# State-space stage of a two-block transformer kernel: VectorE makes the products of both units of a step in front of the masks of the next two units

## The chip, the cores and the metric

The kernel runs on one core of one Trainium2 chip. The metric is the device time of one execution in microseconds (us). Engines are named PE (TensorE; PEld is its weight load), DVE (VectorE), ACT (ScalarE), POOL (GpSimd) and SP (SyncE, which here only issues DMAs).

## The reference

The program is two blocks on 256 tokens of width 1024. The first (two layers of pooling, sparse attention and a feed-forward) is not touched. The second has a state-space branch, an attention branch and a feed-forward. The stage of this study is the state-space branch, run forwards and backwards over the sequence in chunks of 128 tokens, for 32 heads in 4 groups of 8:

```
def ssd_chunked(xh, dt, a_coef, bm, cm):
    ...
    a_cs = jnp.cumsum(a, axis=-1)
    lmat = segsum_exp(a_cs)                       # exp of differences, lower triangle
    cb = jnp.einsum('bclgn,bcsgn->bgcls', cc, bc)
    y_diag = jnp.einsum('bgcls,bgrcls,bcsgrp->bclgrp', cb, lmat, xc)
    ...
    y_off = jnp.einsum('bclgn,bcgrpn,bgrcl->bclgrp', cc, prev, jnp.exp(a_cs))
    return (y_diag + y_off).reshape(bsz, s, g * r, p)

y = y_f + y_b + d_skip.astype(jnp.float32)[:, None] * xh
```

The kernel computes it over all 256 tokens at once: for each head, a matrix of exponentials of decay differences (both directions added) is multiplied by C·B, and the product is multiplied with x.

## The kernel before

All matmuls of weights take each weight panel (1 MB) in two parts: ACT rounds it (`split_hi`, L408), DVE subtracts to get the rest (`split_lo`, L413), and PE does three matmuls a step (L418 to L420). Panels are loaded by SP, in a ring of six (`load`, L342).

The state-space stage has 16 units, two for each of 8 steps (`hu`); a unit `e` is four heads by one half (`st`) of the source tokens. Even steps here are hu = 0, 2, 4, 6; step hu has units 2hu and 2hu+1. Each unit goes through these:

- fetch (SP, L1477): two DMAs that broadcast the decay sums from `dscr` in HBM over the partitions, one "far" (512 KB) and one "near" (256 KB). Unit e uses buffer e % 4 (units 0, 1, 4, 5, ... lie in `mixf`, units 2, 3, 6, 7, ... in `arena`), so its fetch waits until PE is done with unit e - 4 (`e_used`).
- mask (DVE, `mask`, L2023 and L2024): adds the triangle masks; signals `e_mask`.
- decay (ACT, `decay`, L1806 and L1807, four times each): the exponentials; waits for `e_mask`, signals `e_exp`.
- product (DVE, `weigh2`, L2033 and L2034): adds near to far and multiplies by `cb`; waits for `e_exp`, signals `e_mul`.
- matmul (PE, L1637): eight entries, waits for `e_mul`, signals `e_used`.

Every queue is in an order written by hand. PE: in each step a weight panel, in odd steps `prepare(g + 1)`, then the two units. `prepare` makes C·B of the next group (L1606), four transposes of x, then four more (L1615) into the same bank, which wait until ACT has copied C·B out (L1789, `cb_done`). ACT, in each step:

```
nc.scalar.activation(zb[:, 2 * hu:2 * hu + 2, :], blocks2(G2(21 + hu)[:, :]), ACT.Copy).then_inc(gfree[(21 + hu) % 2], 1)
if hu < 7:
    decay(2 * hu + 2)
if hu % 2 and hu < 7:
    ...
    copies(hu // 2 + 1)
if hu < 7:
    decay(2 * hu + 3)
split_hi(act, M2, 25 + hu)
```

`copies` is the copy of C·B and of the two sets of transposes (L1789, L1791, L1793). DVE's step is the code that is changed; its `take_y` (L2042, two instructions) adds the finished y of the step before, and waits for both its units on PE. SP: per step the load of panel 26 + hu, then the fetches of units 2hu + 4 and 2hu + 5, each with its own wait.

Of the kernel before, what the change touches and what calls it, by code (L numbers as in the profile page):

```python
# [95 lines left out]
def build(nc, a, out, layers=DEPTH):  # L96
# [8 lines left out]
    with ctx:  # L105
# [304 lines left out]
        def split_lo(dve, m, k):  # L410

            dve.wait_ge(hi_done, 4 * m + k + 1)
            nc.vector.tensor_tensor(w_lo(m, k), w_raw(m, k), w_hi[slot(k)][:, :].bitcast(F32),  # L413
                                    ALU.subtract).then_inc(lo_done, 1)
# [1486 lines left out]
        def dve_second(dve):  # L1901
# [114 lines left out]
            def mask(e):  # L2016

                st = e % 2
                far, near = eb_far[e % 4][:, :, st * P:(st + 1) * P], eb_near[e % 4]
                dve.wait_ge(db_ready[e % 4], 32 * (e // 4 + 1))  # L2020
                mf, mb = [cst[:, c:c + P].unsqueeze(1).to_broadcast([P, 4, P]) for c in (C_MF, C_MB)]
                m_far, m_near = (mf, mb) if st == 0 else (mb, mf)
                nc.vector.tensor_tensor(far, far, m_far, ALU.add)  # L2023
                nc.vector.tensor_tensor(near, near, m_near, ALU.add).then_inc(e_mask, 1)  # L2024

            def weigh2(e):

                st, g = e % 2, e // 4
                if e % 4 == 0:
                    dve.wait_ge(cb_done, g + 1)  # L2030
                dve.wait_ge(e_exp, e + 1)
                own = eb_far[e % 4][:, :, st * P:(st + 1) * P]
                link(nc.vector.tensor_tensor(own, own, eb_near[e % 4], ALU.add))  # L2033
                nc.vector.tensor_tensor(eb_far[e % 4], eb_far[e % 4], cb[:, g % 2, st, :].unsqueeze(1).to_broadcast([P, 4, T]), ALU.mult)\  # L2034
                    .then_inc(e_mul, 1)

            def take_y(hu):

                dve.wait_ge(e_used, 2 * hu + 2)
                for c in range(2):  # L2040
                    b = 2 * hu + c
                    last = nc.vector.scalar_tensor_tensor(xb[:, b, :], xb[:, b, :], lc2[:, L2_DS + b:L2_DS + b + 1],  # L2042
                                                          bank[hu % 4][:, c * T:(c + 1) * T], ALU.mult, ALU.add)
                last.then_inc(y_out, 1)
# [3 lines left out]
            mask(1)  # L2048
            for hu in range(8):
                weigh2(2 * hu)  # L2050
                if hu < 7:
                    mask(2 * hu + 2)
                if 0 < hu < 7:
                    split_lo(dve, M2, 24 + hu)
                weigh2(2 * hu + 1)
                if hu < 7:
                    mask(2 * hu + 3)
                if hu:
                    dve.wait_ge(xt_mm1, (hu - 1) // 2 + 1)
                    take_y(hu - 1)  # L2060
# [207 lines left out]
        @block.vector  # L2268
        def _(dve):
            link = Chain(dve, dve_links, DVE_LINKS)  # L2270
            for kc in range(KC):

                dve.wait_ge(x_turned, kc // 2 * 2 + 2)
                nc.vector.tensor_copy(x[:, kc, :], bank[kc // 2][:, (kc % 2) * T:(kc % 2 + 1) * T]).then_inc(x_ready, 1)
            dve.wait_ge(c_loaded, 16)

            dve.wait_ge(cact_ready, 1)

            for n, pair in enumerate((0, 2, 3)):
                for half in range(2):  # L2280
                    dve_mod(dve, pair, first_sums[:, 2 * n:2 * n + 2, :], half)
                if pair == 2:
                    split_lo(dve, 0, 0)
                if pair == 0:

                    dve.wait_ge(mod_used, 4)
                    dve.sem_inc(mod_used, 2)
                    dve.sem_inc(mod_links, 6)
            dve_modc(dve, modc_ready, 1, 48, ccol[:, 2 * KC:2 * KC + 16], 3)
            nc.vector.scalar_tensor_tensor(gcol[:, 0:KC], modc[:, 8:16], 1.0, ccol[:, KC:2 * KC], ALU.add, ALU.mult).then_inc(gcol_ready, 1)  # L2290
            dve.wait_ge(gcol_ready, 1)
            split_lo(dve, 0, 1)
            for l in range(layers):
                link.layer(l)
                dve_layer(dve, l, link, l + 1 < layers)
                link.end()
            dve_second(dve)
# [90 lines left out]
```

## Time and profile before

| what | value |
|---|---|
| median of 3 runs | 1305.18 us (1305.1 to 1311.25) |
| the profiled execution's own time | 1311.03 us |
| its span (first to last instruction) | 1308.9 us |
| mean granted PE clock, share of 2.4 GHz | 0.961 |
| stage, unit 0 to unit 15 on PE | 900.68 to 980.2 us of the span |

Start times in all rows are us from the start of the span. In a timeline row the first number is the start, the second the time from the start of the first to the end of the last of its instructions; brackets name the idle time before it and who ended it. Granted clock 1.00 is 2.4 GHz, 0.50 is 1.2 GHz.

### The profile page before, as it was taken

How to read it: one execution, taken by the hardware profiler on the slowest of the kernel's cores; microseconds unless marked ns; L12 is line 12 of the kernel's file. 1: busy time of each engine (PE TensorE's matmuls, PEld its weight loads, DVE VectorE, ACT ScalarE, POOL GpSimd, SP SyncE). 2: the span in 40 equal slices, each digit the busy share in tenths (PEclk: the TensorE clock that was granted, in tenths of full speed). 3: DMA queues.
4: the chain of work that ended last, by engine and by line, in shares of the span. 5: the costliest groups of instructions: out<-in, count | busy, mean ns of one | idle time of the engine just before them, and what ended most of it. 6: DMA issues, size and time to landing. Idle time of an engine off the chain costs nothing.

```text
span 1308.9 us, 20342 instructions
## 1 busy us (share of the span) xinstructions
PE 1226.4 (94%) x8306; PEld 1109.4 (85%) x8306; DVE 935.8 (71%) x1205; ACT 608.3 (46%) x796; POOL 48.2 (4%) x54
## 2 busy tenths in 40 slices
PE   6699999999999999999999999899889999999996
PEld 5688889899889779799998998787769998788885
DVE  5788787786879885765656559887784647755665
ACT  2444335344334543444443525469775643444441
POOL 1003100000000140000000000000000000000000
PEclk7799989999998999899999999899979999999999
DMA  9753365767765432545555543244853464455540
GB/s 378 287 229 121 105 253 220 263 228 268 274 246 212 181 115 97 204 172 184 192 192 225 198 149 129 99 177 161 250 216 129 161 235 151 164 190 193 192 160 33
DMA packets 43804, 249.87 MB, mean 191 GB/s; under 512 B 4208, under 2 KB 12416, under 8 KB 15568
## 3 DMA queue, kind: packets, MB, share of 16 engines
q1 hardware_dynamic: 43280, 246.66, 51.4%
q0 software_dynamic: 448, 2.12, 0.4%
q8 instruction: 56, 0.92, 0.3%
q14 instruction: 20, 0.16, 0.0%
HBM read 247.66 MB, written 1.11 MB: 190 GB/s over the span
## 4 chain that ended last, share of the span: by engine, by line
PE 73%; DVE 15%; DMA 7%; issue 2%; ACT 2%; SPq 0%; POOL 0%; DVEq 0%; ACTq 0%
PE bank L418 15%; PE bank L419 14%; PE bank L420 14%; PE bank L735 12%; PE bank L736 6%; DMA arena<-in_modw 5%; DVE ring_w L413 4%; PE bank L821 2%; DVE macc L1073 2%; DVE arena L1987 1%; PE bank L862 1%; DVE arena L1073 1%; DMA arena<-dscr 1%; PE bank L527 1%; PE bank L534 1%
## 5 line engine op out<-in xcount | busy, mean ns | idle before, releaser
L413 DVE TENSOR_TENSOR ring_w<-raw,w_hi 128x2048 fp32r<-128x2048 f32 x170 | 389.5, 2293 | 157.0 <-ACT w_hi L408 156.5
L408 ACT ACTIVATE w_hi<-raw 128x2048 fp32r<-128x2048 f32 x170 | 324.1, 1910 | 142.6 <-PE bank L420 125.1
L735 PE MATMUL bank<-act,w_hi 128*128 128x512 f32 x768 | 280.7, 407 | 11.5 <-DVE act L1094 5.9
L418 PE MATMUL bank<-act,w_hi 128*128 128x256 f32 x800 | 239.2, 299 | 9.1 <-DVE act L1094 7.5
L419 PE MATMUL bank<-act,w_hi 128*128 128x256 f32 x800 | 231.2, 289 | 0.0
L420 PE MATMUL bank<-act,ring_w 128*128 128x256 f32 x800 | 230.7, 288 | 0.0
L736 PE MATMUL bank<-act,ring_w 128*128 128x256 f32 x768 | 217.8, 284 | 0.0
L735 PEld LDWEIGHTS bank<-act,w_hi 128*128 128x128 f32 x768 | 146.8, 191 | 50.7 <-issue 6.9
L418 PEld LDWEIGHTS bank<-act,w_hi 128*128 128x128 f32 x800 | 158.4, 198 | 19.5 <-issue 17.0
L419 PEld LDWEIGHTS bank<-act,w_hi 128*128 128x128 f32 x800 | 158.9, 199 | 0.1
L418 PE MATMUL bank<-ff_hi,w_hi 128*128 128x256 f32 (+1 forms) x560 | 157.7, 282 | 1.0 <-issue 1.0
L420 PEld LDWEIGHTS bank<-act,ring_w 128*128 128x128 f32 x800 | 158.3, 198 | 0.0
L419 PE MATMUL bank<-ff_lo,w_hi 128*128 128x256 f32 (+1 forms) x560 | 158.1, 282 | 0.0
L420 PE MATMUL bank<-ff_hi,ring_w 128*128 128x256 f32 (+1 forms) x560 | 158.1, 282 | 0.0
L736 PEld LDWEIGHTS bank<-act,ring_w 128*128 128x128 f32 x768 | 148.1, 193 | 0.5
L1028 ACT ACTIVATE arena<-bank 128x256 f32<-128x256 f32 x96 | 36.7, 383 | 160.4 <-PE bank L736 160.0
L418 PEld LDWEIGHTS bank<-ff_hi,w_hi 128*128 128x128 f32 x560 | 106.7, 191 | 2.4 <-issue 1.1
L420 PEld LDWEIGHTS bank<-ff_hi,ring_w 128*128 128x128 f32 x560 | 106.8, 191 | 0.0
L419 PEld LDWEIGHTS bank<-ff_lo,w_hi 128*128 128x128 f32 x560 | 106.8, 191 | 0.0
L1073 DVE SCALAR_TENSOR_TENSOR macc<-arena,cact,macc 128x512 f32<-128x512 f32 x105 | 78.8, 751 | 3.3
L1356 DVE TENSOR_TENSOR arena<-bank,arena 128x256 f32<-128x256 f32 x96 | 38.6, 418 | 51.4 <-ACT arena L1028 51.4
L1035 ACT ACTIVATE ff_hi<-arena 128x512 fp32r<-128x512 f32 x48 | 30.0, 626 | 63.7 <-DVE arena L1358 63.7
(332 smaller groups left out, 1927.4 us busy)
## 6 DMA issues: line engine op xcount, KB each, us to landing
raw<-in_panels SPq DMA_DIRECT2D x170, 1024.0 KB, 4.8
arena<-in_modw SPq DMA_DIRECT2D x48, 1024.0 KB, 6.9
mixf<-dscr SPq DMA_DIRECT2D x8, 512.0 KB, 4.0
arena<-dscr SPq DMA_DIRECT2D x8, 512.0 KB, 5.2
mixf<-dscr SPq DMA_DIRECT2D x8, 256.0 KB, 5.5
arena<-dscr SPq DMA_DIRECT2D x8, 256.0 KB, 6.2
arena<-in_lnr SPq DMA_DIRECT2D x1, 2048.0 KB, 10.8
cst<-in_cst SPq DMA_DIRECT2D x1, 1251.5 KB, 7.9
```

Of the source, the lines that this page charges most:

```text
L408: nc.scalar.activation(w_hi[slot(k)][:, :], w_raw(m, k), ACT.Copy).then_inc(hi_done, 1)
L413: nc.vector.tensor_tensor(w_lo(m, k), w_raw(m, k), w_hi[slot(k)][:, :].bitcast(F32), ALU.subtract).then_inc(lo_done, 1)
L418: nc.tensor.matmul(o, wh, xh, start=start, stop=False, skip_group_check=skip)
L419: nc.tensor.matmul(o, wh, xl, start=False, stop=False, skip_group_check=skip)
L420: return nc.tensor.matmul(o, wl, xh, start=False, stop=stop, skip_group_check=skip)
L735: nc.tensor.matmul(bank[4 + c][:, :], wh[:, s:s + P], act2[:, kc, :, :], start=kc == 0, stop=False)
L736: last = nc.tensor.matmul(bank[4 + c][:, 0:T], wl[:, s:s + P], act_hi[:, kc, :], start=False, stop=kc == KC - 1)
L821: mm = lambda o, w, x, first=False, last=False: nc.tensor.matmul(o, w, x, start=first, stop=last, skip_group_check=True)
L1028: nc.scalar.activation(fr[par][:, c * T:(c + 1) * T], bank[4 + c][:, T:2 * T], ACT.Copy).then_inc(ff_cross, 1)
L1035: nc.scalar.activation(ff_hi[:, par, :], fr[par], ACT.Copy).then_inc(ff_his, 1)
L1073: ins = nc.vector.scalar_tensor_tensor(o, src, c, o, ALU.mult, ALU.add)
L1356: nc.vector.tensor_tensor(fr[par][:, c * T:(c + 1) * T], bank[4 + c][:, 0:T], fr[par][:, c * T:(c + 1) * T], ALU.add).then_inc(ff_sum, 1)
```

## The change

In each step DVE makes the product of the odd unit right behind that of the even unit, then the masks of the next two units, then the split; before, the mask of the next even unit and the split stood between the two products.

```
             mask(1)
             for hu in range(8):
                 weigh2(2 * hu)
+                weigh2(2 * hu + 1)
                 if hu < 7:
                     mask(2 * hu + 2)
+                    mask(2 * hu + 3)
                 if 0 < hu < 7:
                     split_lo(dve, M2, 24 + hu)
-                weigh2(2 * hu + 1)
-                if hu < 7:
-                    mask(2 * hu + 3)
                 if hu:
                     dve.wait_ge(xt_mm1, (hu - 1) // 2 + 1)
                     take_y(hu - 1)
```

VectorE at the start of the stage, before: product 0, mask 2, product 1, mask 3, product 2, mask 4 (units 0, 1, 4 in `mixf`; 2, 3 in `arena`).

```order
L2033 TENSOR_TENSOR mixf<-mixf 128x4x128
L2034 TENSOR_TENSOR mixf<-mixf,arena 128x1024
L2023 TENSOR_TENSOR arena<-arena,cst 128x4x128
L2024 TENSOR_TENSOR arena<-arena,cst 128x512
L2033 TENSOR_TENSOR mixf<-mixf 128x4x128
L2034 TENSOR_TENSOR mixf<-mixf,arena 128x1024
L2023 TENSOR_TENSOR arena<-arena,cst 128x4x128
L2024 TENSOR_TENSOR arena<-arena,cst 128x512
L2033 TENSOR_TENSOR arena<-arena 128x4x128
L2034 TENSOR_TENSOR arena<-arena 128x1024
L2023 TENSOR_TENSOR mixf<-mixf,cst 128x4x128
L2024 TENSOR_TENSOR mixf<-mixf,cst 128x512
```

The same place in the change: products 0 and 1, masks 2 and 3, products 2 and 3.

```order
L2033 TENSOR_TENSOR mixf<-mixf 128x4x128
L2034 TENSOR_TENSOR mixf<-mixf,arena 128x1024
L2033 TENSOR_TENSOR mixf<-mixf 128x4x128
L2034 TENSOR_TENSOR mixf<-mixf,arena 128x1024
L2023 TENSOR_TENSOR arena<-arena,cst 128x4x128
L2024 TENSOR_TENSOR arena<-arena,cst 128x512
L2023 TENSOR_TENSOR arena<-arena,cst 128x4x128
L2024 TENSOR_TENSOR arena<-arena,cst 128x512
L2033 TENSOR_TENSOR arena<-arena 128x4x128
L2034 TENSOR_TENSOR arena<-arena 128x1024
L2033 TENSOR_TENSOR arena<-arena 128x4x128
L2034 TENSOR_TENSOR arena<-arena 128x1024
```

Mask 2 has moved behind product 1, and mask 4 behind product 3.

VectorE in steps 2 and 3, from mask 6 on, before: mask 6, split 26, product 5, mask 7, take_y, product 6, mask 8 (units 5 and 8 in `mixf`; 6 and 7 in `arena`).

```order
L2023 TENSOR_TENSOR arena<-arena,cst 128x4x128
L2024 TENSOR_TENSOR arena<-arena,cst 128x512
L413 TENSOR_TENSOR ring_w<-raw,w_hi 128x2048
L2033 TENSOR_TENSOR mixf<-mixf 128x4x128
L2034 TENSOR_TENSOR mixf<-mixf,arena 128x1024
L2023 TENSOR_TENSOR arena<-arena,cst 128x4x128
L2024 TENSOR_TENSOR arena<-arena,cst 128x512
L2042 SCALAR_TENSOR_TENSOR arena<-arena,bank 128x256 x2
L2033 TENSOR_TENSOR arena<-arena 128x4x128
L2034 TENSOR_TENSOR arena<-arena 128x1024
L2023 TENSOR_TENSOR mixf<-mixf,cst 128x4x128
L2024 TENSOR_TENSOR mixf<-mixf,cst 128x512
```

The same stretch in the change: masks 6 and 7, split 26, take_y, products 6 and 7, mask 8.

```order
L2023 TENSOR_TENSOR arena<-arena,cst 128x4x128
L2024 TENSOR_TENSOR arena<-arena,cst 128x512
L2023 TENSOR_TENSOR arena<-arena,cst 128x4x128
L2024 TENSOR_TENSOR arena<-arena,cst 128x512
L413 TENSOR_TENSOR ring_w<-raw,w_hi 128x2048
L2042 SCALAR_TENSOR_TENSOR arena<-arena,bank 128x256 x2
L2033 TENSOR_TENSOR arena<-arena 128x4x128
L2034 TENSOR_TENSOR arena<-arena 128x1024
L2033 TENSOR_TENSOR arena<-arena 128x4x128
L2034 TENSOR_TENSOR arena<-arena 128x1024
L2023 TENSOR_TENSOR mixf<-mixf,cst 128x4x128
L2024 TENSOR_TENSOR mixf<-mixf,cst 128x512
```

Product 5 has moved ahead of mask 6, and product 7 ahead of mask 8; split 26 stands behind both masks.

## Rows read from the trace of the kernel before

**Rows 1.** The page, part 1: busy us, share of the span, instructions.

```profile
PE 1226.4 (94%) x8306; PEld 1109.4 (85%) x8306; DVE 935.8 (71%) x1205; ACT 608.3 (46%) x796; POOL 48.2 (4%) x54
```

**Rows 2.** Windows from unit 2 to 6 to 10, and behind the stage.

```profile
core 0: us, PE busy (x) PEld busy (x) DVE busy (x) ACT busy (x) POOL busy (x), PEclk, DMA share, GB/s
...
914.31:937.24 22.93, 19.30 (x141) 16.66 (x141) 18.25 (x23) 17.53 (x39) 0.00 (x0) 0.93 0.79 230
937.24:960.63 23.39, 20.57 (x142) 17.32 (x141) 19.55 (x26) 17.54 (x39) 0.00 (x0) 0.85 0.66 225
...
992.70:1040.00 47.30, 46.33 (x362) 45.31 (x362) 24.99 (x24) 28.42 (x34) 0.00 (x0) 1.00 0.43 155
```

**Rows 3.** Waits of PE in the stage: total us, times, longest us.

```profile
PE bank L1637 <- DVE mixf L2034: 10.3, 4, 3.3
PE bank L1637 <- DVE arena L2034: 2.1, 2, 2.0
```

**Rows 4.** Timeline of DVE, steps 0 and 2.

```profile
898.49 0.69 DVE L2033 TENSOR_TENSOR mixf<-mixf 128x512 f32<-128x512 f32 x1 [4.66 <-ACT mixf L1807]
...
900.36 0.68 DVE L2023 TENSOR_TENSOR arena<-arena,cst 128x512 f32<-128x512 f32 x1
...
901.57 0.68 DVE L2033 TENSOR_TENSOR mixf<-mixf 128x512 f32<-128x512 f32 x1
...
914.73 0.87 DVE L2042 SCALAR_TENSOR_TENSOR arena<-arena,bank 128x256 f32<-128x256 f32 x2
915.52 0.69 DVE L2033 TENSOR_TENSOR mixf<-mixf 128x512 f32<-128x512 f32 x1
...
921.11 0.69 DVE L2023 TENSOR_TENSOR arena<-arena,cst 128x512 f32<-128x512 f32 x1 [3.64 <-DMA arena<-dscr]
...
922.32 2.28 DVE L413 TENSOR_TENSOR ring_w<-raw,w_hi 128x2048 fp32r<-128x2048 f32 x1
924.52 0.68 DVE L2033 TENSOR_TENSOR mixf<-mixf 128x512 f32<-128x512 f32 x1
```

**Rows 5.** Timeline of ACT: end of decay 1, decay 4, decay 8, copy of C·B.

```profile
900.77 0.39 ACT L1807 ACTIVATE mixf<-mixf,arena 128x128 f32<-128x128 f32 x1
...
909.81 0.49 ACT L1806 ACTIVATE mixf<-mixf,arena 128x256 f32<-128x256 f32 x1
...
912.29 0.39 ACT L1807 ACTIVATE mixf<-mixf,arena 128x128 f32<-128x128 f32 x1
...
932.77 0.50 ACT L1806 ACTIVATE mixf<-mixf,arena 128x256 f32<-128x256 f32 x1
...
936.00 0.60 ACT L1789 ACTIVATE arena<-bank 128x512 f32<-128x512 f32 x1 [0.37 <-PE bank L1606]
```

**Rows 6.** Timeline of PE: units 2 and 3, unit 5, transposes, units 14 and 15.

```profile
914.31 1.95 PE L1637 MATMUL bank<-arena 128*64 128x256 f32 x16
...
926.52 1.08 PE L1637 MATMUL bank<-mixf,arena 128*64 128x256 f32 x8 [3.32 <-DVE mixf L2034]
...
936.65 0.66 PE L1615 MATMUL bank<-cst,arena 128*128 128x128 f32 x4 [0.31 <-ACT arena L1789]
...
976.10 1.97 PE L1637 MATMUL bank<-arena 128*64 128x256 f32 x8 [1.97 <-DVE arena L2034]
978.25 1.97 PE L1637 MATMUL bank<-arena 128*64 128x256 f32 x8 [0.18 <-DVE arena L2034]
```

**Rows 7.** DMA: issue and us to landing of unit 7's near fetch; unit 9's.

```profile
916.82 0.43 SPq L1477 DMA_DIRECT2D arena<-dscr  x1
...
arena<-dscr SPq DMA_DIRECT2D x1, 256.0 KB, 7.3
...
mixf<-dscr SPq DMA_DIRECT2D x1, 256.0 KB, 5.8
```

**Rows 8.** Windows of low granted clock (columns as in rows 2).

```profile
903.60:906.90 3.30, 3.30 (x14) 2.18 (x15) 3.27 (x5) 3.11 (x10) 0.00 (x0) 0.50 0.56 180
927.40:930.80 3.40, 3.40 (x17) 3.27 (x16) 3.37 (x6) 3.09 (x9) 0.00 (x0) 0.52 0.72 205
```

More of the change, by code:

```diff
@@ L2050, in dve_second @@
                 weigh2(2 * hu)
+                weigh2(2 * hu + 1)
                 if hu < 7:
                     mask(2 * hu + 2)
+                    mask(2 * hu + 3)
                 if 0 < hu < 7:
                     split_lo(dve, M2, 24 + hu)
-                weigh2(2 * hu + 1)
-                if hu < 7:
-                    mask(2 * hu + 3)
                 if hu:
```

## The prediction

> **What bounds the kernel now.** I read the page first. TensorE (PE) is busy 94% of the span [rows 1], so it is the engine whose gaps count. The question is whether the state-space stage, units 0 to 15 from 898 to 980 us, has gaps, and what ends them. The windows by stage show that it has: between the starts of units 2, 6 and 10 lie 22.93 and 23.39 us, of which PE is busy 19.30 and 20.57, at a mean granted clock of 0.93 and 0.85; after the stage, 992.7 to 1040, it is busy 46.3 of 47.3 us at 1.00 [rows 2]. So time won or lost in the stage is passed on whole: nothing behind it has room to take it back.
>
> Next the waits. PE's matmuls at L1637 waited four times, 10.3 us in all, for VectorE's product L2034 on `mixf`, and twice, 2.1 us, for that on `arena` [rows 3]. The first kind is the second unit of an even step: unit 5 starts at 926.52 after a wait of 3.32 us [rows 6]. The chain of time behind it is this: units 2 and 3 finish on PE, SyncE fetches into the buffers they free, VectorE waits 3.64 us until 921.11 for mask 6, splits a panel (922.32 to 924.52), and only then makes product 5 [rows 4]. All that product 5 needed was there long before.
>
> **What the change does, part by part.** No instruction is added or removed. At each step the product of the odd unit moves ahead of the mask of the next even unit; the split moves behind both masks. Durations on VectorE, from start to next start: a product (L2033 and L2034) 1.87 us (898.49 to 900.36), a mask (L2023, L2024) 1.21 (900.36 to 901.57), a split 2.20 (922.32 to 924.52), the two take-y instructions 0.79 (914.73 to 915.52) [rows 4]. When somebody waits for it, the last instruction ends 0.08 us later. On ScalarE one decay is 2.78 us (909.81 to the end of 912.29 + 0.39, less the 0.09 by which the next overlaps), the copy of C·B 0.60, and PE's second four transposes behind it 0.66 [rows 5, 6].
>
> *Won:* product 5, 9 and 13 no longer stand behind a fetch. Product 5 can start as soon as decay 5 is done. PE then does units 4 and 5 together. These are the waits of 10.3 us of [rows 3].
>
> *Lost, first place (steps 0 and 1).* Product 1 needs decay 1, which ends at 900.77 + 0.39 = 901.16 [rows 5]. Mask 2, until now done by 901.57 in front of it, comes behind: product 1 to 903.02, mask 2 to 904.23, mask 3 to 905.44. ScalarE starts decay 2 at 904.3 and ends decay 3 at 904.3 + 2 x 2.78 = 909.9. Product 3 runs 910.0 to 911.9, mask 4, now behind it, to 913.2. Decay 4 started at 909.81 [rows 5]; it now runs 913.2 to 916.0. The copy of C·B stands behind decay 4 in ScalarE's queue, and PE's transposes wait for that copy: 916.0 + 0.6 + 0.6 puts unit 2 at 917.2, where it stood at 914.31 [rows 6]. That is +2.9 us, and PE waits some 5 us in front of those transposes.
>
> *Lost, second place (each pair of steps).* The same queue of ScalarE decides again. Mask 6 finds its data at 921.11, but mask 7 is now next, with split, take-y and products behind it, and its second fetch is issued at 916.82 and takes 7.3 us: it lands at 924.1, 7.9 us after unit 3 ended (914.31 + 1.95) [rows 6, 7]. Until now nobody waited for it. This wait is not in the trace; its bounds are that 7.9 (the two fetches together) and 6.3 (the second fetch on its own: unit 5 ends at 927.6, and the near part issued about 928.06 takes 5.8 [rows 6, 7]). I take 7.4, nearer the first, since the fetches stay close together. Then: mask 7 1.21, split 2.20, take-y 0.79, products 6 and 7 3.74, mask 8 1.29, in sum 9.23; then decay 8 2.8, copy 0.6, transposes 0.66, in sum 4.1. Until now mask 8 did not stand behind product 7, and ScalarE had room: it was 0.37 us early at the copy of 936.00 [rows 5].
>
> The units' own time before the fetch depends on the clock. At full rate two units take 1.95 us; at half rate one takes 1.97 (976.10 and 978.25) [rows 6]. In this trace the granted clock was 0.50 at 903.6 to 906.9 and about half at 927.4 to 930.8, that is 1.8 and 4.2 us after PE had begun to wait (901.76, 923.2) [rows 8]. The waits in front of the transposes will be 4 to 5 us, so I take units 2/3, 6/7 and 10/11 at half rate, 1.2 GHz: 3.9 us. A pair of steps is then 3.9 + 7.4 + 9.23 + 4.1 = 24.6 us.
>
> *Sum.* Unit 2 at 917.2, unit 6 at 941.8, unit 10 at 966.4. At the end: 966.4 + 3.9 + 7.4, mask 15 1.21, split 2.20, take-y 0.79, products 14 and 15 1.87 + 1.95: unit 15 at 985.8, where it stood at 978.25 [rows 6]. **+7.6 us.** The profiled execution took 1311.03 us (span 1308.9 and 2.1 around it), so it would become 1318.6; that execution is like the slowest of the three runs shown. Against their median, 1305.18, the sum gives **1312.8 us**.
>
> At no cost: the split now later (split 26 at 931 instead of 924) is wanted by PE for its panel only two steps on, more than 10 us later; take-y waits for nothing new; the weights' loads stand behind the fetches on SyncE and move with them, but the next is read by ScalarE only a step later. Were that cover gone, a late split would cost at most its own 2.2 us.
>
> The Trainium skill speaks against this order too: "DMA: Bandwidth & Descriptors", Rules for kernel authors, says to issue a transfer early and wait on it late with work between, and the change puts two such waits together ahead of work that needs neither. On the size of the wait the same page, Bandwidth, has 341 GB/s for a transfer of 1 MB; an estimate from that figure is 4.6 us for the 1.5 MB of two fetches, which would land the second one before mask 7 wants it. By that the sum would be about 2 to 3 us a pair lower; the trace has it landed after 7.9 us, and the measurement decides.
>
> **The rivals.**
>
> *A. Forecast (0.50):* PE's wait moves from the odd unit to the transposes, and the units behind it run at half rate. With landings of 6.8 to 7.9 us it gives +5.5 to +10: 1311 to 1315.
>
> *B. The same move at little cost (0.32).* PE keeps 2.4 GHz through these waits, or the second fetch lands sooner. At full rate a pair is 1.95 + 7.9 + 9.23 + 4.1 = 23.2; unit 15 comes at 981.4, +3.2, and its own 1.97 us and the panel behind it lose some 2 us of half rate: +1. With landings at 6.3 us it is 1.6 us less in each of three turns: -3.5. So 1302 to 1310. For it: unit 5 still ran at full rate after 3.32 us of waiting. Against it: the other waits were followed at once by half-rate units.
>
> *C. Faster (0.07).* The waits of 10.3 us vanish with the half-rate stretches behind them (3.3 + 3.4 + about 6.7 us, half of each lost: 6.7) and nothing takes their place: -10 to -17, 1288 to 1295. It decides at the C·B copy: mask 4, 8, 12 must come no more than some 0.4 us later than now, which is ScalarE's room at 936.00 [rows 5]. The rows say that mask 4 alone comes over 3 us late. The Trainium skill's "Perfetto Trace Analysis", Optimization Strategy, advises just what the change does: find the gaps on the engine that bounds and make what they wait for start sooner.
>
> *D. Much slower (0.11).* The fetches, now issued in two tight groups a pair (units 4 and 5 also end together), collide with each other and the weight loads, and masks 8 and 9 wait too; half rate covers panels that decide. Each pair at 26 to 27 us: +10 to +16, 1315 to 1321.
>
> **How the numbers follow.** About 0.5% (6.5 us) is what a measurement of this kernel can tell from none; the bounds are 1298.7 and 1311.7. Of A, three quarters lie above 1311.7, with D 0.49 slower. The rest of A and nearly all of B make 0.43 same; C and a sliver of B 0.08 faster. The likeliest case has 1311 to 1315 for its own; to leave out no more than 2 in 10 the range goes down over most of B to 1303 and up into D to 1319.
>
> **What the changed profile would show.** L1637 no longer waits for VectorE on `mixf` at units 5, 9 and 13 (right on the win). L1615 waits for ScalarE's L1789 4 to 5 us, three times, instead of 0.3. VectorE waits for a fetch at the masks twice in even steps, the second time 1 to 3 us. Decay 4 starts at 913, not 909.8; unit 2 at 917.2; units 2, 6 and 10 about 24.6 us apart, the L1637 groups behind the waits with 1.97 us for eight. If the transposes don't wait, or the pairs are under 22.9 us apart, the step that fails is the queue of ScalarE; if they are 23 us apart with full-rate units, it is the clock; if mask 7 doesn't wait, it is the landing.

## The result, and the profile after

The changed kernel took 1317.81 us (median of 5 runs, 1315.88 to 1322.76), the kernel before beside it 1306.18 (5 runs); the ratio is 1.0074, 95% interval 1.0053 to 1.0094: slower by 7 to 12 us. The forecast was +7.6 us, 1312.8, in a range of 1303 to 1319. The profiled execution took 1320.11 us, its span 1318.0 us, 9.1 over that of before. Both profiled executions lie above the median of their kernel, by 2.3 us here and by 4.8 us before (1311.03 against 1306.18).

First the waits of PE in the stage (total us, times, longest us), which answer to [rows 3]:

```profile
PE bank L1615 <- ACT arena L1789: 15.6, 3, 5.3
PE bank L1637 <- DVE arena L2034: 5.2, 1, 5.2
PE bank L1637 <- DVE mixf L2034: 1.4, 1, 1.4
```

The waits for products on `mixf`, four times and 10.3 us before, are down to one of 1.4. In their place PE waits three times, 15.6 us in all, for ScalarE's copy of C·B, for which it waited 0.9 us in the three groups before:

```profile
PE bank L1615 <- ACT arena L1789: 0.9, 3, 0.3
```

The waits of PE in the stage are 22.2 us instead of 13.3.

The timeline of PE, which answers to [rows 6]:

```profile
910.28 1.03 PE L1606 MATMUL bank<-arena 128*128 128x256 f32 x4
911.14 0.60 PE L1615 MATMUL bank<-cst,arena 128*128 128x128 f32 x4
916.88 1.11 PE L1615 MATMUL bank<-cst,arena 128*128 128x128 f32 x4 [5.14 <-ACT arena L1789]
917.93 3.45 PE L1637 MATMUL bank<-arena 128*64 128x256 f32 x16
...
927.25 1.95 PE L1637 MATMUL bank<-mixf,arena 128*64 128x256 f32 x16
...
942.63 3.05 PE L1637 MATMUL bank<-arena 128*64 128x256 f32 x16
...
967.12 3.68 PE L1637 MATMUL bank<-arena 128*64 128x256 f32 x16
...
984.45 3.75 PE L1637 MATMUL bank<-arena 128*64 128x256 f32 x16 [5.19 <-DVE arena L2034]
```

PE makes C·B at 910.28, earlier than it did before, and then stands still for 5.14 us in front of the second transposes. Units 2 and 3 start at 917.93 instead of 914.31 and take 3.45 us instead of 1.95. Units 4 and 5 run together at 927.25, as they were meant to. Units 2, 6 and 10 lie 24.70 and 24.49 us apart instead of 22.93 and 23.39, and unit 15 ends at 988.2 instead of 980.2.

The timeline of VectorE shows the two waits for fetches in step 2, and what stands behind them; it answers to [rows 4]:

```profile
925.22 0.69 DVE L2023 TENSOR_TENSOR arena<-arena,cst 128x512 f32<-128x512 f32 x1 [1.85 <-DMA arena<-dscr]
925.83 0.69 DVE L2024 TENSOR_TENSOR arena<-arena,cst 128x512 f32<-128x512 f32 x1
928.93 0.69 DVE L2023 TENSOR_TENSOR arena<-arena,cst 128x512 f32<-128x512 f32 x1 [2.41 <-DMA arena<-dscr]
929.54 0.69 DVE L2024 TENSOR_TENSOR arena<-arena,cst 128x512 f32<-128x512 f32 x1
930.14 2.29 DVE L413 TENSOR_TENSOR ring_w<-raw,w_hi 128x2048 fp32r<-128x2048 f32 x1
...
936.85 0.69 DVE L2023 TENSOR_TENSOR mixf<-mixf,cst 128x512 f32<-128x512 f32 x1
```

Mask 7 waits 2.41 us, then come split, take-y and products 6 and 7, and only at 936.85 mask 8. ScalarE's timeline takes it from there and answers to [rows 5]:

```profile
913.47 0.51 ACT L1806 ACTIVATE mixf<-mixf,arena 128x256 f32<-128x256 f32 x1 [0.94 <-DVE mixf L2024]
...
916.25 0.58 ACT L1789 ACTIVATE arena<-bank 128x512 f32<-128x512 f32 x1
...
938.18 0.51 ACT L1806 ACTIVATE mixf<-mixf,arena 128x256 f32<-128x256 f32 x1 [2.75 <-DVE mixf L2024]
...
940.96 0.57 ACT L1789 ACTIVATE arena<-bank 128x512 f32<-128x512 f32 x1
```

ScalarE sits idle for 2.75 us waiting for mask 8, while the copy that PE waits for stands right behind that decay in its queue and has had its input since 936 (C·B started at 934.98 and took 1.03 us). Last, the windows (columns as in [rows 2]): the two turns, and what is behind the stage.

```profile
917.93:942.63 24.70, 19.56 (x141) 16.23 (x140) 18.28 (x23) 17.51 (x39) 0.00 (x0) 0.91 0.67 213
942.63:967.12 24.49, 19.18 (x142) 16.11 (x141) 18.01 (x22) 17.51 (x39) 0.00 (x0) 0.92 0.65 215
...
992.70:1040.00 47.30, 47.30 (x373) 46.45 (x372) 22.34 (x19) 25.13 (x30) 0.00 (x0) 1.00 0.40 139
```

PE's busy time for the first turn is about the old one, 19.56 against 19.30, and for the second it is less, 19.18 against 20.57; the turns are longer by PE's waiting. The whole stage, before and then changed, says the same:

```profile
900.68:980.22 79.54, 66.25 (x454) 53.07 (x453) 64.59 (x79) 63.31 (x139) 0.00 (x0) 0.86 0.67 225
900.88:988.20 87.32, 65.10 (x454) 51.85 (x453) 65.48 (x79) 64.95 (x141) 0.00 (x0) 0.87 0.61 205
```

PE is busy 1.15 us less than before and waits 8.9 us more. The granted clock is as low as it was, 0.87 against 0.86: the half rate has moved to other matmuls and has not grown. Behind the stage PE is full, so nothing is taken back. Where the 9.1 us of the span are: 0.2 before unit 0, 7.8 in the stage (from the start of unit 0 to the end of unit 15 87.3 us instead of 79.5), 1.1 behind it.

### The profile page after: what moved, and what is told of

Its sections match the earlier page's. It is cut to its first block, busy times and chain, and to the rows that moved or that the text cites. A ratio compares the mean times of both kernels' runs of the same rounds, so it can differ in the third digit from the quotient of the medians.

```text
span 1318.0 us, 20342 instructions
## 1 busy us (share of the span) xinstructions
PE 1225.7 (93%) x8306; PEld 1108.6 (84%) x8306; DVE 936.8 (71%) x1205; ACT 608.2 (46%) x796; POOL 48.2 (4%) x54
## 3 DMA queue, kind: packets, MB, share of 16 engines
HBM read 247.66 MB, written 1.11 MB: 189 GB/s over the span
## 4 chain that ended last, share of the span: by engine, by line
PE 70%; DVE 16%; DMA 7%; ACT 3%; issue 3%; SPq 0%; POOL 0%; DVEq 0%; ACTq 0%
PE bank L418 14%; PE bank L419 14%; PE bank L420 14%; PE bank L735 11%; PE bank L736 6%; DMA arena<-in_modw 5%; DVE ring_w L413 4%; PE bank L821 2%; DVE macc L1073 2%; DMA arena<-dscr 2%; DVE arena L1987 1%; PE bank L862 1%; DVE arena L1073 1%; PE bank L1637 1%; PE bank L527 1%
## 5 line engine op out<-in xcount | busy, mean ns | idle before, releaser
L735 PEld LDWEIGHTS bank<-act,w_hi 128*128 128x128 f32 x768 | 146.1, 190 | 51.1 <-issue 6.9
L418 PEld LDWEIGHTS bank<-act,w_hi 128*128 128x128 f32 x800 | 155.9, 195 | 18.9 <-issue 16.8
L419 PEld LDWEIGHTS bank<-act,w_hi 128*128 128x128 f32 x800 | 156.4, 195 | 0.1
```

The costliest lines, as they stand in the source:

```text
L418: nc.tensor.matmul(o, wh, xh, start=start, stop=False, skip_group_check=skip)
L419: nc.tensor.matmul(o, wh, xl, start=False, stop=False, skip_group_check=skip)
L735: nc.tensor.matmul(bank[4 + c][:, :], wh[:, s:s + P], act2[:, kc, :, :], start=kc == 0, stop=False)
```

## The experiments

Two theories stood against each other. **Q**: what turns the change into a loss is the order of ScalarE's queue (the decay that waits for a late mask stands in front of the copy of C·B), made longer by VectorE's queue (the wait for the second fetch stands in front of the split) and by PE's half rate after its waits. **R**: the loss is in the transfers themselves, which now come in tight groups. "Stage" is from the start of unit 0 to the end of unit 15 in the profiled execution. Each ratio is to the kernel before, run beside it.

| kernel | median us | ratio to before, 95% | stage us |
|---|---|---|---|
| before | 1306.18 to 1307.62 | 1 | 79.5 |
| changed | 1317.81 | 1.0074 (1.0053 to 1.0094) | 87.3 |
| changed, copies first | 1301.38; again 1300.03 | 0.9949 (0.9936 to 0.9962); 0.9939 (0.9921 to 0.9957) | 70.8; 70.3 |
| changed, split between masks | 1310.16 | 1.0022 (1.0008 to 1.0035) | 79.3 |
| before, products early in steps 2, 4, 6 | 1306.79 | 0.9986 (0.9970 to 1.0002) | 74.3 |
| changed, extra matmuls | 1313.19; 1313.82 | 1.0041 (1.0023 to 1.0058); 1.0052 (1.0032 to 1.0073) | 85.0; 84.3 |
| before, copies first | 1309.47 | 1.0016 (0.9997 to 1.0034) | 78.5 |
| before, change in steps 0 and 1 | 1313.06 | 1.0048 (1.0026 to 1.0070) | 83.1 |
| before, change in odd steps | 1310.96 | 1.0020 (1.0007 to 1.0032) | 79.3 |
| everything that helped, in one | 1303.70 | 0.9970 (0.9953 to 0.9987) | 71.1 |
| changed, copies first and split between masks | 1299.27 | 0.9932 (0.9915 to 0.9949) | 70.9 |

### ScalarE's copies in front of the decay

```
                 if hu % 2 and hu < 7:
                     ...
                     copies(hu // 2 + 1)
+                if hu < 7:
+                    decay(2 * hu + 2)
```

The lines with + stood in front of that block. 

> The changed kernel, with ScalarE's order altered in odd steps: the copies of C·B and of the transposes stand in front of the decay of the next even unit, not behind it. Theory (ScalarE's queue behind the late mask holds the copy of C·B): PE's wait at the second transposes, 5.1 to 5.3 us three times now, falls under 1 us, the units behind run at full rate, and units 2, 6 and 10 lie under 21 us apart instead of 24.7 and 24.5; time 12 to 18 us under the changed kernel, 1300 to 1306. Rival (what costs is DMA: the fetches issued in tight groups and the wait of mask 7): the pairs stay near 24 us, and the time stays within 4 us of 1318.

Measured: 1301.38 us, 16 us under the changed kernel and under the kernel before as well (0.9949). The waits of PE in its stage:

```profile
PE bank L1637 <- DVE arena L2034: 6.3, 1, 6.3
PE bank L1615 <- ACT arena L1789: 3.6, 3, 1.3
PE bank L1637 <- DVE mixf L2034: 2.0, 2, 1.4
```

And its PE timeline:

```profile
912.42 0.66 PE L1615 MATMUL bank<-cst,arena 128*128 128x128 f32 x4 [1.33 <-ACT arena L1789]
913.01 1.95 PE L1637 MATMUL bank<-arena 128*64 128x256 f32 x16
...
930.94 0.66 PE L1615 MATMUL bank<-cst,arena 128*128 128x128 f32 x4 [0.91 <-ACT arena L1789]
931.53 1.95 PE L1637 MATMUL bank<-arena 128*64 128x256 f32 x16
...
951.19 1.95 PE L1637 MATMUL bank<-arena 128*64 128x256 f32 x16
```

The turns are 18.5 and 19.7 us, the waits at the transposes 0.9 to 1.3 us (I had put "under 1"), and the units 2 to 11 run at full rate. R is out as the cause. The fetches are issued as tightly here, and in the first turn the second one is no sooner there: mask 7 starts 8.8 us after unit 3's end (913.01 + 1.95), where it was 7.55 us in the changed kernel:

```profile
923.78 0.69 DVE L2023 TENSOR_TENSOR arena<-arena,cst 128x512 f32<-128x512 f32 x1 [1.34 <-DMA arena<-dscr]
```

Still VectorE waits only 1.7 us for fetches in the whole stage, against 12.6 in the changed kernel, and the turn is 6.2 us shorter. Theory Q's first part is shown.

The window over its stage tells where the time went (columns as in [rows 2]):

```profile
900.23:971.04 70.81, 58.95 (x454) 48.43 (x453) 64.84 (x79) 63.38 (x140) 0.00 (x0) 0.96 0.74 253
```

Against the changed kernel PE waits 10.3 us less and is busy 6.2 us less. Against the kernel before it waits only 1.4 us less (11.9 against 13.3), but is busy 7.3 us less for the same matmuls, at a granted clock of 0.96 instead of 0.86. So in these two profiles most of what is gained over before is half rate that is gone, not waiting. Part of that may be the execution: in three other profiles with the old order of ScalarE (split between masks, early products, odd steps) the stage's clock is 0.91, with 62 to 64 us busy.

### The split between the two masks

```
                     mask(2 * hu + 2)
-                    mask(2 * hu + 3)
                 if 0 < hu < 7:
                     split_lo(dve, M2, 24 + hu)
+                if hu < 7:
+                    mask(2 * hu + 3)
```

> The changed kernel with the split put back in front of the second mask (products of both units, mask, split, mask). Theory: the wait of mask 7, 11 and 15 for the second fetch (2.4 to 2.65 us now) is hidden under the split of 2.2 us, so each of three turns is some 1.5 to 2.2 us shorter, and the time is 4 to 7 us under the changed kernel, 1311 to 1314; unit 2 stays at 917.9, as that loss comes from steps 0 and 1. Rival (the landing does not matter, since the decay and the copy decide): no change, 1318.

Measured: 1310.16 us, 7.7 under the changed kernel (6.8 by the ratios), a little more than expected; the stage is 8.0 us shorter. VectorE in step 2, mask 6 and mask 7:

```profile
923.46 0.69 DVE L2023 TENSOR_TENSOR arena<-arena,cst 128x512 f32<-128x512 f32 x1 [1.55 <-DMA arena<-dscr]
...
927.36 0.69 DVE L2023 TENSOR_TENSOR arena<-arena,cst 128x512 f32<-128x512 f32 x1 [0.41 <-DMA arena<-dscr]
```

Of the 2.41 us that mask 7 waited, 0.41 are left; the transfer took as long as in the changed kernel (mask 7 starts 7.5 us after unit 3's end in both), and the split filled the time. On PE the first group of transposes still waits 5.14 us, the second and third only 3.30 and 3.56 us, and behind the second wait units 6 and 7 ran at full rate:

```profile
915.41 1.12 PE L1615 MATMUL bank<-cst,arena 128*128 128x128 f32 x4 [5.14 <-ACT arena L1789]
...
938.21 0.66 PE L1615 MATMUL bank<-cst,arena 128*128 128x128 f32 x4 [3.30 <-ACT arena L1789]
938.79 1.95 PE L1637 MATMUL bank<-arena 128*64 128x256 f32 x16
```

So the queueing of work behind the second fetch is a real part of the loss, and it brings some of the half rate with it.

### The win alone: products early in steps 2, 4 and 6

```
+                early = hu in (2, 4, 6)
                 weigh2(2 * hu)
+                if early:
+                    weigh2(2 * hu + 1)
                 ...
-                weigh2(2 * hu + 1)
+                if not early:
+                    weigh2(2 * hu + 1)
```

> The kernel before, where only steps 2, 4 and 6 make the product of the odd unit early (product, product, mask, split, mask); steps 0, 1, 3, 5 and 7 keep their order. Theory: the waits of PE for the product on the mixf buffers at units 5, 9 and 13 (3.3, 2.5, 2.6 us) go, nothing comes behind a product that ScalarE's copy needs, and the time is 3 to 7 us under the kernel before, 1299 to 1303. Rival (the early product as such costs, since it moves the second mask): at or over the kernel before, 1306 or more.

Measured: 1306.79 us, ratio 0.9986 with an interval that includes 1. The stage is 5.2 us shorter in the profile, but the median is only 0.4 us under that of before, and the ratio says 1.8 us, between 3.9 less and 0.3 more. PE's waits in that stage:

```profile
PE bank L1615 <- ACT arena L1789: 5.8, 3, 2.8
PE bank L1637 <- DVE arena L2034: 4.6, 2, 4.4
PE bank L1637 <- DVE mixf L2034: 1.8, 1, 1.8
```

The waits at units 5, 9 and 13, 8.5 of the 10.3 us, are gone. But with nothing done to masks 4, 8 and 12, PE now waits up to 2.8 us for the copy of C·B: it arrives there sooner, and ScalarE's room there was 0.39 and 0.37 us in two groups and 1.63 us in the third. PE's waits in the stage are 12.2 us instead of 13.3, so nearly all that was removed has come back at other places. So most of the win that the change aimed at was never to be had with ScalarE's queue in that order. The expectation missed: 3 to 7 us was too much for the time, and its step "nothing comes behind a product that ScalarE's copy needs" overlooked that PE reaches the copy sooner.

### Extra matmuls in front of the transposes

```
+                    if st and g:
+                        free2(pe, 22 + 2 * g)
+                        for _ in range(36):
+                            nc.tensor.matmul(G2(22 + 2 * g)[:, 0:T], act_hi[:, 0, 0:P], act_hi[:, 1, :], start=True, stop=True)
                     if st:
                         pe.wait_ge(cb_done, g + 1)
```

The first form wrote to the bank of the panel just made (`21 + 2 * g`), so part of z, the input of the SiLU gate, is replaced in it. 

> The changed kernel with 36 extra matmuls on PE (256 columns each, about 4.3 us at full rate, result not used) in front of the second transposes of groups 1 to 3, where PE waits 5.1 to 5.3 us. Theory (part of the loss is the half clock that follows those waits): the transposes and the two units behind them run at 2.4 GHz, 1.95 instead of 3.05 to 3.7 us, the fetches start earlier, each turn is 1 to 2 us shorter, and the time is 4 to 7 us under the changed kernel, 1311 to 1314. Rival (the clock doesn't decide, as the landing of the second fetch is fixed by the DMA engines): no change, 1316 to 1319.

The second form leaves all results whole. 

> The experiment with 36 extra matmuls in the changed kernel, now into the PSUM bank that the next panel will overwrite, so that nothing of the result is lost. Theory and rival as there; after 1313.2 us for the first form, I expect 1310 to 1315 for this one by the theory, and 1316 to 1320 by the rival that the first form was quicker for another reason.

Measured: 1313.19 and 1313.82 us, 4.6 and 4.0 under the changed kernel, as the theory had it. The changed kernel was not run again beside them; by the ratios to before the gain is 4.3 and 2.9 us, and the intervals of the ratios (1.0023 to 1.0058, 1.0032 to 1.0073) overlap that of the changed kernel (1.0053 to 1.0094) a little, so the size is less sure than the medians make it look. The second form's PE timeline:

```profile
930.96 4.55 PE L1615 MATMUL bank<-act 128*128 128x256 f32 x36
936.86 0.66 PE L1619 MATMUL bank<-cst,arena 128*128 128x128 f32 x4 [1.36 <-ACT arena L1793]
937.45 1.95 PE L1641 MATMUL bank<-arena 128*64 128x256 f32 x16
```

(L1641 is L1637, and L1615 is the extra matmul, in that file.) The units behind take 1.95 us instead of 3.05 to 3.68, and the stage is 3.0 us shorter, although PE does more work. So some 3 to 4 us of the change's time hang on the half clock behind its waits, through the later start of the fetches. The rest stays.

### Copies first in the kernel before

The same edit of ScalarE's order, on the kernel before. 

> The kernel before, with only ScalarE's order altered in odd steps as in the first experiment: the copies in front of the decay of the next even unit. A control: if that order were a gain of its own, the gain of the first experiment would say nothing on the change. Theory: in the order of before PE reaches the transposes late, because product 5 still stands behind a fetch, and ScalarE had some room at the copy, so it gains nothing; decay 8 now stands behind PE and comes later; time 1305 to 1311, not faster than before. Rival (the order of ScalarE is a gain of its own): 1300 to 1303, and then the change is neutral or a loss even with the room made for it.

Measured: 1309.47 us, ratio 1.0016 (0.9997 to 1.0034), no gain, as the theory had it. PE still waits 12.2 us, four times, for the products on `mixf`, and ScalarE now waits for PE, 7.9 us:

```profile
PE bank L1637 <- DVE mixf L2034: 12.2, 4, 3.6
...
ACT arena L1789 <- PE bank L1606: 7.9, 3, 3.1
```

So neither edit is a gain alone: the order of VectorE is +0.7%, that of ScalarE about 0, and both together -0.5 to -0.6%.

### The change in steps 0 and 1 alone, and in odd steps alone

The condition `hu < 2` (then `hu % 2 == 1`) selects the new order; the other steps keep the old. 

> The kernel before, with the change made in steps 0 and 1 alone; steps 2 to 7 in the order of before. Theory (the first place of the loss): unit 2 starts at 917.2 to 917.9 in the span instead of 914.3, behind a wait of PE of about 5 us at the second transposes, and units 2 and 3 run at half rate; later steps take their old pace, so the time is 3 to 6 us over the kernel before, 1309 to 1313. Rival (the shift is taken up in the later steps by the waits that stand there anyway): within 1.5 us of before.

Measured: 1313.06 us, ratio 1.0048. In its profile:

```profile
917.13 1.11 PE L1615 MATMUL bank<-cst,arena 128*128 128x128 f32 x4 [5.15 <-ACT arena L1789]
918.17 3.40 PE L1637 MATMUL bank<-arena 128*64 128x256 f32 x16
```

Unit 2 starts 17.0 us after unit 0, where it was 13.6 before: +3.4, and later steps don't take it back (stage +3.6). The time is 3.4 to 9 us over before by the interval, where 3 to 6 had been expected. The first place of the loss is shown.

> The kernel before, with the change made in steps 1, 3, 5 and 7 alone. There no product waits for a fetch, so nothing is won. Theory: masks 4, 8 and 12 come 1.9 us later, behind the product of the odd unit, less the split of 2.2 us that no longer stands in front of what follows; ScalarE had 0.4 us of room at the copy in two groups and 1.6 in the third, so PE waits 1 to 2 us at the second transposes, and the time is 1 to 5 us over before, 1308 to 1312. Rival (the late mask only costs through the tighter fetches of even steps): within 1 us of before.

Measured: 1310.96 us, ratio 1.0020, as expected by the median. The profile is less clear: the transposes wait 0.82, 0.87 and 2.37 us, where the theory had 1 to 2, but the stage is no longer than before (79.3). PE waits 2.4 us more in it than before and is busy 2.7 us less (63.5 against 66.25), at a granted clock of 0.91 against 0.86; whether the change of order brings that or the execution does is not shown. This share is therefore not settled: 1 to 4 us by the interval of the ratio, nothing by the stage.

### Toward a better kernel

> What the experiments point to: ScalarE's copies in front of the decay in odd steps (first experiment); from step 2 on the product of the odd unit early, with the split between the two masks (second); steps 0 and 1 in the order of before; and the split and the take-y of step 6 behind products 14 and 15, for which PE waited 6.3 us in the first experiment. Theory: 3 to 6 us under the first experiment's 1301.4, 1295 to 1299, as PE no longer waits for a split there. Rival (the rest of the wait is decay 15 behind mask 15's fetch, not the split): within 1.5 us of 1301.4.

Measured: 1303.70 us, ratio 0.9970. This missed. It took the copies first, the early product and the split between the masks from step 2 on, and put split and take-y of step 6 behind products 14 and 15. Its PE timeline at the end:

```profile
965.17 1.98 PE L1637 MATMUL bank<-arena 128*64 128x256 f32 x8 [4.71 <-DVE arena L2034]
967.84 1.98 PE L1637 MATMUL bank<-arena 128*64 128x256 f32 x8 [0.70 <-DVE arena L2034]
```

The wait is still 4.71 us and the stage, 71.1 us, no shorter than with the copies alone (70.8): without the split VectorE waits 0.36 and 0.81 us for decays 14 and 15 themselves. The rival of that expectation does not hold as it stands either, since the time is 2.3 us over 1301.4, and decay 15 did not wait for mask 15. This is mask 15, which waits for its fetch:

```profile
961.41 0.69 DVE L2023 TENSOR_TENSOR arena<-arena,cst 128x512 f32<-128x512 f32 x1 [1.28 <-DMA arena<-dscr]
```

And this is the start of decay 15, right behind decay 14 and with no gap:

```profile
962.94 0.49 ACT L1806 ACTIVATE arena<-arena 128x256 f32<-128x256 f32 x1
```

Mask 15 is done at 962.71, decay 14 at 963.04. Decay 14 waited for mask 14, and that waited for no fetch; it stood behind product 13. Why this kernel is no faster than the one with the copies alone is not shown beyond that.

> The changed kernel with both repairs: ScalarE's copies in front of the decay in odd steps, and the split between the two masks; nothing else. Theory (two waits that add up): the repaired copy order left VectorE's wait for the second fetch at 1.3 us or less, so little is left for the split to hide, and the time is 0 to 2 us under the first experiment, 1299 to 1302 where that one gives 1301.4. Rival (the split in front of the second mask delays decay of the odd unit, which is next on ScalarE, now that the copies don't hold it): 1 to 3 us over it, 1302 to 1305.

> The first experiment's kernel once more, beside the one with both repairs on the same chip: 1300 to 1303, ratio to before 0.994 to 0.997.

Measured, side by side: 1299.27 us (0.9932, 0.9915 to 0.9949) and 1300.03 us (0.9939, 0.9921 to 0.9957). They can't be told apart, as the theory had it, and both beat both kernels; they are about 8 us under before, where the first run of the copies alone was 5.8 under. With the copies out of the way the split's place hardly matters.

## Why the prediction was right, point by point

- **PE is full behind the stage, so the loss is passed on whole.** Right: 47.30 of 47.3 us busy there, and 7.8 of the 9.1 us of the span arose in the stage, in four parts: +3.4 up to unit 2, +1.8 and +1.1 in the two turns, +1.5 from unit 10 to the end. The sum had +2.9, +1.7, +1.2 and +1.8.
- **First place, +2.9 us at unit 2.** Right, a little short: unit 2 stands 17.05 us behind unit 0, where it was 13.63, +3.4. The term that was small is the second transposes, which ran at half rate, 1.11 us instead of 0.66. The experiment on steps 0 and 1 shows the same +3.4 with nothing else changed.
- **ScalarE's queue decides.** Right, and shown: with the copies in front of the decay the waits at the transposes fall from 15.6 to 3.6 us, and the time by 16 us.
- **The second fetch's landing, 7.4 us after unit 3's end.** Right: from the ends of units 3, 7 and 11 to masks 7, 11 and 15 (928.93, 953.42, 978.17) it was 7.55, 7.7 and 7.4 us. The experiment that puts the split back shows that the order behind this wait, not the transfer, is what costs. The estimate from the 341 GB/s for 1 MB in the Trainium skill's "DMA: Bandwidth & Descriptors", Bandwidth, a row for transfers issued from GpSimd, was off here for those of SyncE: 4.6 us for the two, where 7.4 to 7.7 were measured. The rule of the Trainium skill's "DMA: Bandwidth & Descriptors", Rules for kernel authors, to do compute between issue and wait, agrees with the 7.7 us that putting the split back gained; once the copies stood first it gained nothing that can be told (1299.27 against 1300.03).
- **Half rate behind the waits.** Right in kind, too large for the units: they took 3.05 to 3.68 us for two, for which 3.9 was put in. Left out was the same half rate for the transposes in front of them, 1.11 us instead of 0.66, three times. The extra matmuls give 3 to 4 us back. Over the whole stage the half rate did not grow (clock 0.87 against 0.86): what it costs behind these waits, it no longer costs elsewhere.
- **A pair of steps is 24.6 us.** Measured 24.70 and 24.49. That it fits to 0.1 us is in part luck, as errors cancel: the units were 0.45 and 0.85 us shorter than put in, the landing 0.15 and 0.3 longer, decay, copy and transposes 0.4 longer (4.5 against 4.1).
- **The sum, +7.6 us.** The stage came to +7.8. The time came to 1.0074, +6.9 to +12.3 us, so 1312.8 was low by some 2 us against the ratio and by 5 against this median; one of these 5 is the median of before, 1306.18 in place of 1305.18. What the sum left out is outside the stage: 1.3 us in this profile. In the profiles of this study unit 0 starts anywhere from 897.5 to 904.4 us and what lies behind unit 15 takes 326 to 332, in code that is the same in all. One profile doesn't give the median to better than some 3 us; the early products (stage -5.2, ratio -1.8) and the odd steps (stage -0.2, ratio +2.6) show it.
- **The win, put at the 10.3 us of waits.** The waits at units 5, 9 and 13 did go, but they are 8.5 us of the 10.3; the other 1.8 is that of unit 1, which does not stand behind a fetch and is 1.4 in the changed kernel. As a price for rival C this was too high: alone the early products were worth 5.2 us in the stage and at most 4 in the time. The rest stands at the next wait, which rival C's own condition named. The 6.7 us that rival C gave for half rate fit better: with the copies first PE is busy 7.3 us less than before. The rule of the Trainium skill's "Perfetto Trace Analysis", Optimization Strategy, to make what the gaps wait for start sooner, did not pay by itself (0.9986, 0.9970 to 1.0002); it paid once ScalarE's order had been changed too (0.9949).
- **Rival B's range.** Its sums, +1 and -3.5, give 1302 to 1306; the 1310 at its upper end doesn't follow from them.
- **At no cost: the later split, masks 8 and 9.** Right, but for mask 13, which waited 0.55 us for its fetch; rival D's collisions hardly showed.

## What to carry to other kernels

When a wait of the engine that bounds is removed, look in the trace for the room at its next wait: here it was some 0.4 us in two groups of three, so most of a win of 8.5 us could not arrive. An instruction moved ahead in one in-order queue moves everything else back, and the cost shows where another in-order queue puts an unrelated, urgent instruction behind the late one; changing the order in both queues together was worth 0.5 to 0.6%, either one alone nothing or less. Put independent work between two waits for transfers, not behind both; it was worth 7.7 us here while the late mask held the copy up, and nothing measurable after that.

## What the runs showed of the hardware

Waits of PE of much the same length were not always followed by the same clock. In the experiment with the split between the masks the second transposes waited 3.30 us and the units behind ran at full rate (1.95 us for two), but after 3.56 us in the next group the two took 3.32 us; in the trace of before a wait of 1.81 us was followed by half rate at once. The lengths of the unchanged part behind the stage go with its clock in the same way: 326.4 to 326.8 us in the five profiles in which its granted clock was 0.99, 328.6 to 331.5 us in the eight with 0.97 or 0.98.
